# Hybrid encoder step: who casts the weights' high part in the FoX and delta groups

## The chip, the cores and the metric

The kernel runs on one core of one Trainium2 chip. The metric is device time in microseconds of one execution; the kernel before takes 3208.89 us, the median of three runs (3205.90 to 3210.63).

## The reference

One inference step through two layers of a trunk with three parallel branches. There are 1024 prompt tokens and 64 tokens of a running stream, 1088 columns in all, of 1024 features. Each layer does this (cut):

```python
h = rmsnorm(x, norm_w) * (1.0 + scale) + shift      # scale, shift, gate from the conditioning
proj = h @ w_in                                     # one wide projection
o_ret  = rmsnorm(retention(rotary(rq), rotary(rk), rv)) * silu(rz)
o_fox  = softmax(fq fk^T / 8 + cumulative log forget, causal) fv * silu(fz)
q, k, v = silu(causal_conv(gq, gk, gv)); q, k = l2norm(q), l2norm(k)
o_gdn  = rmsnorm(gated_delta_rule(q, k, v, g, beta)) * silu(gz)
br = each branch @ w_branch;  x = x + gate * (sum(br * sigmoid(mg)) @ w_out)
```

A final RMSNorm follows the second layer. All is in float32. The projection is what fills TensorE.

## The kernel before, in words

Features lie in the 128 partitions, tokens in the free dimension. The wide projection is cut into blocks of 128 output columns, 77 a layer. A block is 1024 x 128 weights, loaded by DMA into one of six slots of `wraw` (128 x 1024 floats). To keep float32 accuracy with TensorE's one-pass float32 format, each operand is split in a high part (the value rounded to that format, by a cast) and a low part (the value less the high part); a product is three matmuls: high by high, high by low, low by high (`three`, L246 to L250). The activations `hs` are split once a layer. A weight block is split into `ws`, which has two places, used in turn: block b goes to place (b + 1) % 2, where block b - 2 was.

`split_block` (L298) does both halves on GpSimd: it waits until the slot is loaded, casts (L302), waits for its own cast, subtracts (L304) and adds one to `split_ready`. What calls it waits first until TensorE has done the block before the last, on `proj_done`, which counts blocks in thirds: 1088 columns are three segments, each a PSUM bank, an "entry" of eight turns of three matmuls. `await_split` lets TensorE begin a block, and lets the SP queue load into a slot again (`load_ahead`, five blocks ahead).

A layer runs as a row of programs with a barrier of all engines between them: a norm phase, two retention groups, four FoX groups (two heads each, L940), four delta groups (one head each, L1232), a merge. In each group TensorE projects six or seven blocks and does the attention work of two heads or of one; its program is written out by hand: `turns(fill, n)` puts n turns of projection between two pieces of attention work. A group's first block was split by the group before, its last split is that of the next group's first block. ScalarE takes each entry out of PSUM (`take`, `take_into`, `take_raw`, L280 to L296) and adds one to `evacuated`; TensorE has two banks for entries, so it begins entry n only when entry n - 2 has been taken.

On ScalarE a FoX group copies q and k, takes the first block's three entries, and then goes through nine query tiles: two Exp (L1136), then as many takes (`taken(m)`) as TensorE's fill has made ready. GpSimd's program there is a split, four additions of the mask into `fd` (L1031, L1034), and the other splits. VectorE does maxima, copies of probabilities and outputs.

A delta group begins with a causal convolution of k, q and v, x = 1, 0, 2, on tiles of SBUF. VectorE copies three columns of history for each (L1643) and clears some corners (`cleared`); ScalarE multiplies by the first tap (`tap`, L1501, one instruction for the prompt and one for the stream); VectorE adds the other three (L1658, six instructions for each x). ScalarE then does silu (L1507), square (L1511), and TensorE sums the squares over the features with a matrix of ones (L329) into a ring of five banks; ScalarE reads these sums with Ln (L1525) and makes the inverse root by Exp (L1575, L1579), VectorE scales (L1671). In between ScalarE takes the entries of the first block, which is v. `kept(m)` takes the later entries, at places written out between the levels and steps. GpSimd's program is: split of block first + 1; `kdc` (L1339); split of first + 2; products for beta and the decay (L1344, L1345); masks of four levels (L1348); two memsets; q times the decay (L1354); and the splits of first + 3 to first + 6.

Of the kernel before, what the change touches and what calls it, by code (L numbers as in the profile page):

```python
# [22 lines left out]
F32 = mybir.dt.float32  # L23
F32R = mybir.dt.float32r
ALU = mybir.AluOpType
# [16 lines left out]
N_BLOCKS = 77  # L42
# [71 lines left out]
LOADS = {}  # L114
# [6 lines left out]
def build(nc, A, O):  # L121
    with ExitStack() as ctx:
# [163 lines left out]
        def take_into(act, e, s, first_bank, banks, buf):  # L286

            act.wait_ge(proj_done, e + 1)
            for u, c, w in RAW_SEGS[s]:
                ins = act.activation(buf[:, u:u + w], ps[:, first_bank + e % banks, c:c + w], ACT.Copy)  # L290
            ins.then_inc(evacuated, 1)

        def take_raw(act, e, e0, first_bank, banks):

            x, s = divmod(e - e0, 3)
            take_into(act, e, s, first_bank, banks, raw_qk[:, x, :])  # L296

        def split_block(pool, L, b):  # L298

            slot, to, n = slot_of(b), (b + 1) % 2, L * N_BLOCKS + b + 1  # L300
            pool.wait_ge(slot_loaded[slot], 16 * LOADS[L, b])
            pool.tensor_copy(ws[:, to, 0], wraw[:, slot]).then_inc(split_hi, 1)  # L302
            pool.wait_ge(split_hi, n)
            pool.tensor_tensor(ws[:, to, 1], wraw[:, slot], ws[:, to, 0].bitcast(F32), ALU.subtract)\  # L304
                .then_inc(split_ready, 1)
# [634 lines left out]
        def fox_group(L, g, ph):  # L940
# [61 lines left out]
            with nc.Block() as block:  # L1002
# [22 lines left out]

                @block.gpsimd
                def _(pool):
                    split_block(pool, L, first + 1)
                    pool.wait_ge(hist_loaded, 16)
                    for h in range(2):  # L1030
                        pool.tensor_tensor(fd[:, h, 0:8, :], Q4(fk[:, h, 0:SEQ]),  # L1031
                                           causal.unsqueeze(1).to_broadcast([P, 8, P]), ALU.add)\
                            .then_inc(level_mask, 1)
                        pool.tensor_tensor(fd[:, h, 8, 0:DEC], fk[:, h, SCAN_OFF:FKEYS], causal[:, 0:DEC],  # L1034
                                           ALU.add).then_inc(level_mask, 1)
                    split_blocks(pool, L, first, [3, 6, 9, 12, 15, 18])

                @block.tensor
                def _(pe):
# [68 lines left out]

                @block.scalar
                def _(act):  # L1110
                    for x, dst in enumerate((qT, kT)):
                        for i, (u, a, w) in enumerate(PIECES):
                            b = SCAN_OFF if x == 1 and i == 1 else a
                            act.activation(dst[:, b:b + w], raw_qk[:, x, u:u + w], ACT.Copy).then_inc(act_took, 1)
                    for s, (a, w) in enumerate(SEGS):
                        take(act, s, B0, NB, vT[:, a:a + w])

                    def taken(m):

                        if m < 3:  # L1120
                            a, w = SEGS[m]
                            take(act, 3 + m, B0, NB, zs[:, a:a + w], ACT.Silu)
                        elif m < 9:
                            a, w = SEGS[m % 3]
                            take(act, 3 + m, B0, NB, gbuf[m // 3 - 1][:, a:a + w])
                        else:
                            take_raw(act, 3 + m, 12, B0, NB)

                    took = 0
                    for t in range(9):  # L1130
                        rows = P if t < 8 else DEC
                        n = sum(b[1] for b in blocks_of(t))
                        for h in range(2):
                            s = 2 * t + h
                            act.wait_ge(exps, s + 1)
                            act.activation(lg[0:rows, h, 0:n], lg[0:rows, h, 0:n], ACT.Exp,  # L1136
                                           bias=mx[0:rows, s, 2:3], accum_out=mx[0:rows, s, 3:4])\
                                .then_inc(probs, 1)
                        while took < filled(t) // 8:
                            taken(took)  # L1140
                            took += 1
                    for m in range(took, 15):
                        taken(m)
# [88 lines left out]
        def delta_group(L, g, ph):  # L1232
# [70 lines left out]
            with nc.Block() as block:  # L1303
# [30 lines left out]

                @block.gpsimd
                def _(pool):
                    split_block(pool, L, first + 1)
                    pool.wait_ge(params_loaded, 80)
                    pool.tensor_tensor(kdc.unsqueeze(2), Q4(Grow)[:, :, P - 1:P], gcol.unsqueeze(2),  # L1339
                                       ALU.subtract).then_inc(decays, 1)  # L1340
                    pool.wait_ge(proj_done, 3)
                    split_block(pool, L, first + 2)
                    pool.wait_ge(exps, 1)
                    pool.tensor_tensor(brow, brow, E, ALU.mult).then_inc(beta_decay, 1)  # L1344
                    pool.tensor_tensor(Q4(E), Q4(E), tiles_of(upper), ALU.mult).then_inc(beta_decay, 1)  # L1345
                    pool.wait_ge(diag_ready, 1)
                    for i in range(len(SMALL)):
                        pool.tensor_tensor(LMc[i], LTc, small_of(2 + i), ALU.mult).then_inc(level_mask, 1)  # L1348
                    pool.wait_ge(bank_ready, 6)
                    pool.memset(XT, 0.0).then_inc(level_mask, 1)  # L1350
                    pool.memset(Q4(X)[0:64, :, 32:64], 0.0).then_inc(level_mask, 1)
                    pool.wait_ge(bank_ready, 12)
                    pool.wait_ge(exps, 3)
                    pool.tensor_tensor(qT, qT, Grow, ALU.mult).then_inc(decays, 1)  # L1354
                    pool.wait_ge(proj_done, 6)
                    split_block(pool, L, first + 3)
                    for b in range(4, DELTA_N + 1):
                        pool.wait_ge(proj_done, 3 * b - 3)
                        split_block(pool, L, first + b)

                @block.tensor
                def _(pe):
# [134 lines left out]
                def _(act):  # L1497
# [15 lines left out]
                    def kept(m):  # L1513

                        a, w = SEGS[m % 3]
                        if m < 9:
                            take(act, 3 + m, B0, NB, (zs, *gbuf)[m // 3][:, a:a + w])
                        else:
                            take_raw(act, 3 + m, 12, B0, NB)

                    def roots_of(x, first):

# [31 lines left out]

                    act.wait_ge(cleared, 9)
                    tap(1)
                    tap(0)
                    take_into(act, 0, 0, B0, NB, ub[2])
                    silu(1, 1)
# [7 lines left out]
                    silu(0, 2)  # L1567
                    square(0, 2)
                    take_into(act, 2, 2, B0, NB, ub[2])
                    act.wait_ge(evacuated, 3)  # L1570
                    tap(2)
                    roots_of(1, 0)
# [556 lines left out]
```

## Time and profile before

| | us |
|---|---|
| median of three runs | 3208.89 |
| the profiled execution, its own time | 3208.62 |
| span, first to last instruction | 3206.2 |
| VectorE busy | 1095.6 |
| ScalarE busy | 1017.2 |
| GpSimd busy | 799.8 |
| mean granted clock of TensorE | 0.985 |

The span is what the trace covers; the execution's own time is 2.4 us longer. PE is TensorE's matmuls, PEld its weight loads, DVE is VectorE, ACT is ScalarE, POOL is GpSimd, SP issues the DMAs. In timelines times count from the span's start; equal instructions in a row are merged, "x4" is their number, and a bracket is idle time of the engine ahead of the instruction, with what ended it; PEq or POOLq there is the engine's sequencer, at a barrier. L and a number is the line in the kernel before. A FoX group lasts some 112 us and a delta group some 114; the eight of each kind run the same program.

### The profile page before, as it was taken

What the parts mean: (1) busy time and instruction counts of PE and PEld (TensorE: products, weight loads), DVE (VectorE), ACT (ScalarE), POOL (GpSimd) and SP (SyncE); (2) the same over time, 40 slices, a digit from 0 to 9 for tenths busy, and PEclk for the clock granted to TensorE, in tenths of its full rate; (3) what the DMA queues carried; (4) which work ended last, traced back from release to release, by engine and by line L of the source; (5) the groups of instructions that cost most, each with busy time, mean ns of one, the idle gap of its engine ahead of it and who ended that gap; (6) DMA issues with size and microseconds to landing.
All of it is one profiled execution on the core that took longest, in us unless ns stands there. A gap on an engine that the chain in (4) does not pass through costs nothing. (4 is left out here: it accounts for less than half of the span.)

```text
span 3206.2 us, 55431 instructions
## 1 busy us (share of the span) xinstructions
PE 3006.2 (94%) x23900; PEld 2694.3 (84%) x23900; DVE 1095.6 (34%) x2533; ACT 1017.2 (32%) x1826; POOL 799.8 (25%) x520
## 2 busy tenths in 40 slices
PE   5899999999999999999989999999999999999996
PEld 2887888888888898999857888888888898899995
DVE  1412133343524433155143212333344424422631
ACT  2211333223434544222041214233225534531201
POOL 0121222212323322432112112122213323323320
PEclk9899999999999999999989999999999999999998
DMA  7212122212112111253442202112212212123324
GB/s 269 74 36 93 57 75 81 91 39 89 57 52 56 58 46 55 97 179 97 145 151 86 92 30 97 52 71 82 95 35 64 59 52 56 59 85 137 130 97 166
DMA packets 109890, 275.92 MB, mean 86 GB/s; under 512 B 38288, under 2 KB 44560, under 8 KB 108496
## 3 DMA queue, kind: packets, MB, share of 16 engines
q1 hardware_dynamic: 109648, 272.39, 25.0%
q8 instruction: 189, 3.10, 0.4%
q14 instruction: 53, 0.43, 0.0%
HBM read 214.75 MB, written 62.05 MB: 86 GB/s over the span
## 5 line engine op out<-in xcount | busy, mean ns | idle before, releaser
L248 PE MATMUL ps<-sb_h_split,sb_w_split 128*128 128x364 f32 (+1 forms) x3312 | 1180.1, 356 | 57.5 <-PEq L221 29.8
L249 PE MATMUL ps<-sb_h_split,sb_w_split 128*128 128x364 f32 (+1 forms) x3312 | 1091.4, 330 | 0.0
L250 PE MATMUL ps<-sb_h_split,sb_w_split 128*128 128x364 f32 (+1 forms) x3312 | 1091.0, 329 | 0.0
L248 PEld LDWEIGHTS ps<-sb_h_split,sb_w_split 128*128 128x128 f32 x3312 | 627.5, 189 | 125.7 <-issue 79.9
L302 POOL CAST sb_w_split<-sb_w_raw 128x1024 fp32r<-128x1024 f32 x154 | 166.7, 1082 | 2001.4 <-PE ps L250 1659.8
L249 PEld LDWEIGHTS ps<-sb_h_split,sb_w_split 128*128 128x128 f32 x3312 | 628.6, 190 | 6.4
L250 PEld LDWEIGHTS ps<-sb_h_split,sb_w_split 128*128 128x128 f32 x3312 | 626.1, 189 | 0.1
L304 POOL TENSOR_TENSOR sb_w_split<-sb_w_raw,sb_w_split 128x1024 fp32r<-128x1024 f32 x154 | 370.2, 2404 | 12.3
L1195 DVE COPY sb_fox<-ps 128x512 f32<-128x512 f32 (+3 forms) x208 | 109.0, 541 | 330.9 <-PE ps L1086 330.4
L290 ACT ACTIVATE sb_raw_qk<-ps 128x364 f32<-128x364 f32 (+2 forms) x176 | 64.5, 393 | 328.2 <-PE ps L250 328.2
L1136 ACT ACTIVATE sb_fox<-sb_fox 128x128 f32<-128x128 f32 (+5 forms) x144 | 111.2, 773 | 94.0 <-DVE sb_fox L1173 93.8
L284 ACT ACTIVATE sb_fox<-ps 128x364 f32<-128x364 f32 (+1 forms) x96 | 45.5, 474 | 296.3 <-PE ps L250 296.3
L249 PE MATMUL ps<-sb_h_split,sb_wb_split 128*128 128x364 f32 (+1 forms) x384 | 125.8, 328 | 0.0
L248 PE MATMUL ps<-sb_h_split,sb_wb_split 128*128 128x364 f32 (+1 forms) x384 | 125.7, 327 | 0.0
L250 PE MATMUL ps<-sb_h_split,sb_wb_split 128*128 128x364 f32 (+1 forms) x384 | 125.7, 327 | 0.0
L1086 PE MATMUL ps<-sb_masks,sb_fox 128*128 128x128 f32 (+1 forms) x656 | 105.9, 268 | 0.0
L1167 DVE CUSTOM_DVE_ANT_0 sb_fox<-ps,sb_fox 128x128 f32<-128x128 f32 x144 | 39.9, 277 | 167.9 <-PE ps L1052 124.7
L1086 PEld LDWEIGHTS ps<-sb_masks,sb_fox 128*128 128x128 f32 (+1 forms) x656 | 79.7, 139 | 14.9 <-issue 6.6
L1052 PE MATMUL ps<-sb_fox 64*128 64x512 f32 (+3 forms) x448 | 88.8, 503 | 0.0
L1163 DVE CUSTOM_DVE_ANT_0 sb_fox<-ps,sb_fox 128x256 f32<-128x256 f32 (+7 forms) x128 | 86.3, 674 | 0.0
L1097 PE MATMUL ps<-sb_fox 128*64 128x128 f32 (+2 forms) x1312 | 84.6, 272 | 1.4 <-DVE sb_fox L1195 1.3
L248 PE MATMUL ps<-sb_w_split,sb_h_split 128*128 128x256 f32 x288 | 84.5, 294 | 0.0
(263 smaller groups left out, 4381.5 us busy)
## 6 DMA issues: line engine op xcount, KB each, us to landing
sb_w_raw<-in_wblk SPq DMA_DIRECT2D x154, 512.0 KB, 4.7
sb_raw_qk<-scratch_gate SPq DMA_DIRECT2D x24, 544.0 KB, 3.6
sb_fox<-scratch_fcum SPq DMA_DIRECT2D x8, 1600.0 KB, 7.1
sb_w_raw<-in_wbr SPq DMA_DIRECT2D x48, 256.0 KB, 4.1
sb_w_raw<-in_adaw SPq DMA_DIRECT2D x20, 512.0 KB, 15.9
sb_norm_layer<-scratch_x SPq DMA_DIRECT2D x8, 1088.0 KB, 9.1
scratch_gate<-sb_fox SPq DMA_DIRECT2D x16, 544.0 KB
scratch_gate<-sb_delta SPq DMA_DIRECT2D x16, 544.0 KB
```

Source lines behind the costliest of these rows:

```text
L248: pe.matmul(out, w_hi, x_hi, start=first, stop=False)
L249: pe.matmul(out, w_hi, x_lo, start=False, stop=False)
L250: return pe.matmul(out, w_lo, x_hi, start=False, stop=last)
L290: ins = act.activation(buf[:, u:u + w], ps[:, first_bank + e % banks, c:c + w], ACT.Copy)
L302: pool.tensor_copy(ws[:, to, 0], wraw[:, slot]).then_inc(split_hi, 1)
L304: pool.tensor_tensor(ws[:, to, 1], wraw[:, slot], ws[:, to, 0].bitcast(F32), ALU.subtract)\
L1052: mm = pe.matmul(ps[0:rows, 2 * h + a // 512, 0:w], qT[64 * h:64 * h + 64, P * t:P * t + rows], kT[64 * h:64 * h + 64, lo + a:lo + a + w], ...
L1086: mm = pe.transpose(ps[0:w, b, P * j:P * j + rows], lg[0:rows, h, (c + j) * P:(c + j) * P + w], ident[0:rows, 0:rows])
L1097: pe.matmul(ps[64 * h:64 * h + 64, b, 0:rows], V[0:w, vt, 64 * h:64 * h + 64], PT[0:w, h, P * c:P * c + rows], start=(c == 0), stop=(c == ...
L1136: act.activation(lg[0:rows, h, 0:n], lg[0:rows, h, 0:n], ACT.Exp, bias=mx[0:rows, s, 2:3], accum_out=mx[0:rows, s, 3:4])\
L1163: dve.tensor_tensor_reduce(out=lg[0:rows, h, 0:n], in0=src[:, 0:n], in1=fk[0:rows, h, lo:lo + n], scale=0.125, scalar=-3e38, op0=ALU.subtr ...
L1195: ins = dve.tensor_copy(dst[:, 0:full, 0:rows], src[:, 0:full, 0:rows])
```

## The change

In FoX and delta groups the split is shared. ScalarE does the cast (`split_high`), GpSimd waits for it on `split_hi` and subtracts (`split_low`). GpSimd no longer waits for `proj_done`; ScalarE's cast stands in its program behind the take of the last entry of the block that used the place: for first + 3 to first + 6 after m = 2, 5, 8, 11. The cast of first + 1 stands at the start of the FoX group and, in the delta group, between the taps of k and q; that of first + 2 behind the first block's last take. Norm, retention and merge keep `split_block`.

```diff
+        def split_high(act, L, b):
+
+            slot, to = slot_of(b), (b + 1) % 2
+            act.wait_ge(slot_loaded[slot], 16 * LOADS[L, b])
+            act.activation(ws[:, to, 0], wraw[:, slot], ACT.Copy).then_inc(split_hi, 1)
+
+        def split_low(pool, L, b):
+
+            slot, to, n = slot_of(b), (b + 1) % 2, L * N_BLOCKS + b + 1
+            pool.wait_ge(split_hi, n)
+            pool.tensor_tensor(ws[:, to, 1], wraw[:, slot], ws[:, to, 0].bitcast(F32), ALU.subtract)\
+                .then_inc(split_ready, 1)
...
 # FoX, GpSimd
-                    split_block(pool, L, first + 1)
+                    split_low(pool, L, first + 1)
...
-                    split_blocks(pool, L, first, [3, 6, 9, 12, 15, 18])
+                    for b in range(2, FOX_N + 1):
+                        split_low(pool, L, first + b)
...
 # FoX, ScalarE
+                    split_high(act, L, first + 1)
                     for x, dst in enumerate((qT, kT)):
...
                         take(act, s, B0, NB, vT[:, a:a + w])
+                    split_high(act, L, first + 2)
...
                             take_raw(act, 3 + m, 12, B0, NB)
+                        if m % 3 == 2 and m < 12:
+                            split_high(act, L, first + 3 + m // 3)
...
 # delta, GpSimd
-                    split_block(pool, L, first + 1)
+                    split_low(pool, L, first + 1)
                     pool.wait_ge(params_loaded, 80)
...
-                    pool.wait_ge(proj_done, 3)
-                    split_block(pool, L, first + 2)
+                    split_low(pool, L, first + 2)
...
-                    pool.wait_ge(proj_done, 6)
-                    split_block(pool, L, first + 3)
+                    split_low(pool, L, first + 3)
                     for b in range(4, DELTA_N + 1):
-                        pool.wait_ge(proj_done, 3 * b - 3)
-                        split_block(pool, L, first + b)
+                        split_low(pool, L, first + b)
...
 # delta, ScalarE
                             take_raw(act, 3 + m, 12, B0, NB)
+                        if m % 3 == 2 and m < 12:
+                            split_high(act, L, first + 3 + m // 3)
...
                     tap(1)
+                    split_high(act, L, first + 1)
                     tap(0)
...
                     take_into(act, 2, 2, B0, NB, ub[2])
+                    split_high(act, L, first + 2)
                     act.wait_ge(evacuated, 3)
                     tap(2)
```

## Rows read from the trace of the kernel before

**Rows 1.** The page: busy us (share of the span) xinstructions of each engine

```profile
PE 3006.2 (94%) x23900; PEld 2694.3 (84%) x23900; DVE 1095.6 (34%) x2533; ACT 1017.2 (32%) x1826; POOL 799.8 (25%) x520
```

**Rows 2.** Waits of PE: engine, line <- releaser: us in total, times, longest

```profile
PE ps L708 <- DVE sb_ret L888: 14.4, 4, 4.3
PE ps L329 <- ACT sb_delta L1525: 14.1, 8, 1.8
```

**Rows 3.** Lines of GpSimd: xcount | busy us, mean ns | idle before <- releasers

```profile
L304 POOL TENSOR_TENSOR sb_w_split<-sb_w_raw,sb_w_split 128x1024 fp32r<-128x1024 f32 x154 | 370.2, 2404 | 12.3
L302 POOL CAST sb_w_split<-sb_w_raw 128x1024 fp32r<-128x1024 f32 x154 | 166.7, 1082 | 2001.4 <-PE ps L250 1659.8 <-POOLq L221 260.0 <-DMA sb_w_raw<-in_wblk 81.4
```

**Rows 4.** Timeline of ScalarE, second delta group: start, us, instruction [idle before <- releaser]

```profile
958.19 2.67 ACT L1501 ACTIVATE sb_delta<-sb_raw_qk,sb_delta_small 128x1024 f32<-128x1024 f32 x4 [2.77 <-DVE sb_delta L1649]
...
964.33 1.12 ACT L1507 ACTIVATE sb_delta<-sb_delta 128x1088 f32<-128x1088 f32 x1 [1.80 <-DVE sb_delta L1658]
...
971.63 0.51 ACT L290 ACTIVATE sb_delta<-ps 128x296 f32<-128x296 f32 x2
972.17 1.39 ACT L1501 ACTIVATE sb_delta<-sb_delta,sb_delta_small 128x1024 f32<-128x1024 f32 x2
...
974.87 2.83 ACT L1525 ACTIVATE sb_delta<-ps,sb_consts 128x364 f32<-128x364 f32 x6
```

**Rows 5.** Timeline of PE in the same group, at L329

```profile
975.49 0.87 PE L329 MATMUL ps<-sb_delta,sb_masks 128*128 128x360 f32 x2 [1.76 <-ACT sb_delta L1525]
```

**Rows 6.** Timeline of VectorE in the same group

```profile
956.48 1.10 DVE L1643 COPY sb_raw_qk<-sb_delta_small 128x3 f32<-128x3 f32 x2 [5.92 <-PEq L221]
957.50 0.16 DVE L1643 COPY sb_delta<-sb_delta_small 128x3 f32<-128x3 f32 x1
...
959.69 9.03 DVE L1658 SCALAR_TENSOR_TENSOR sb_delta<-sb_raw_qk,sb_delta_small,sb_delta 128x1024 f32<-128x1024 f32 x12 [1.54 <-ACT sb_delta L1501]
...
980.16 1.29 DVE L1671 TENSOR_TENSOR sb_delta<-sb_delta 128x1088 f32<-128x1088 f32 x1 [2.05 <-ACT sb_delta L1575]
...
988.95 0.46 DVE L1685 TENSOR_TENSOR sb_delta<-sb_delta,sb_masks 128x288 f32<-128x288 f32 x1
989.45 0.94 DVE L1686 TENSOR_TENSOR sb_delta<-sb_masks,sb_delta 128x288 f32<-128x288 f32 x1
```

**Rows 7.** Timeline of GpSimd in the same group

```profile
956.45 1.04 POOL L302 CAST sb_w_split<-sb_w_raw 128x1024 fp32r<-128x1024 f32 x1 [11.69 <-POOLq L221]
...
968.75 1.04 POOL L302 CAST sb_w_split<-sb_w_raw 128x1024 fp32r<-128x1024 f32 x1 [3.19 <-PE ps L250]
...
989.00 3.56 POOL L1348 TENSOR_TENSOR sb_delta<-sb_delta,sb_masks 128x288 f32<-128x288 f32 x4 [1.08 <-DVE sb_delta L1682]
```

**Rows 8.** Timeline of GpSimd in the first norm phase: a subtract

```profile
104.69 3.39 POOL L304 TENSOR_TENSOR sb_w_split<-sb_w_raw,sb_w_split 128x1024 fp32r<-128x1024 f32 x1
```

**Rows 9.** Timeline of VectorE in the first norm phase, the same moment

```profile
104.17 1.65 DVE L612 SCALAR_TENSOR_TENSOR sb_norm_layer<-sb_norm_layer 96x1152 f32<-96x1152 f32 x1
```

**Rows 10.** Lines of ScalarE by form: two copies of this width | busy us, mean ns

```profile
L1114 ACT ACTIVATE sb_fox<-sb_raw_qk 128x1024 f32<-128x1024 f32 x16 | 16.9, 1054 | 8.4 <-PEq L221 8.4
...
L1928 ACT ACTIVATE sb_h_split<-sb_h_split 128x1088 fp32r<-128x1088 f32 x16 | 16.4, 1099 | 17.8 <-DMA sb_h_split<-scratch_o 17.8
```

**Rows 11.** Timeline of ScalarE in the second fox group: holes behind the places

```profile
510.40 0.47 ACT L284 ACTIVATE sb_fox<-ps 128x364 f32<-128x364 f32 x1 [2.02 <-PE ps L250]
...
519.52 0.40 ACT L1136 ACTIVATE sb_fox<-sb_fox 128x128 f32<-128x128 f32 x1 [0.67 <-DVE sb_fox L1173]
...
560.62 0.94 ACT L1136 ACTIVATE sb_fox<-sb_fox 128x768 f32<-128x768 f32 x1 [2.16 <-DVE sb_fox L1173]
```

**Rows 12.** Timeline of ScalarE, second delta group, behind the last of the four takes

```profile
1058.17 0.28 ACT L1614 ACTIVATE sb_delta<-ps 128x128 f32<-128x128 f32 x1 [1.52 <-PE ps L1490]
```

**Rows 13.** Windows: length, busy us of PE, PEld, DVE, ACT, POOL, granted clock, DMA

```profile
270.50:273.90 3.40, 3.40 (x19) 3.40 (x17) 3.30 (x7) 0.00 (x0) 0.00 (x0) 0.50 1.03 412
...
1707.00:1712.00 5.00, 5.00 (x44) 5.00 (x43) 4.86 (x8) 0.00 (x0) 0.00 (x0) 1.00 1.03 415
```

## Prediction

> **What bounds the kernel now.** I read the busy times first, then PE's waits, then the timelines of one stage. PE is busy 94% of the span [rows 1]; it sets the time, so an edit counts only where it makes PE wait, or ends a wait of PE. GpSimd sits idle 2001.4 us ahead of its weight casts, most of it until PE has finished with the buffer [rows 3], and the waits of PE name no GpSimd instruction of the weight split at all: half a split is taken from an engine that nobody waits for. What PE does wait for in the edited stages is ScalarE, once in each of the eight delta groups: at L329 for the Ln of L1525, 14.1 us in all, 8 times, 1.8 us at most [rows 2]. L329 sums squares over the features; its sixth bank comes free only when ScalarE has read the first. So the front of a delta group is a chain on ScalarE and VectorE, and PE stands at its end [rows 5]. I follow the second group; L1501, L1525 and L1643 come round in all eight.
>
> In that front [rows 4]: tap(1) and tap(0) start at 958.19; silu(1) at 964.33 has waited 1.80 us for VectorE's convolution; the last piece of the first block is taken at 971.63, tap(2) follows at 972.17, and the first Ln at 974.87 lets PE go on at 975.49. From silu(1) to that Ln no row of ScalarE has an idle time behind it: the engine is at work without a hole. Whatever is put into this stretch, or delays its beginning, moves PE by the same amount, and behind it all engines of the group are moved together.
>
> **Part 1: GpSimd's cast goes from the group's start.** After the barrier GpSimd casts at 956.45 for 1.04 us [rows 7]. VectorE's first copy, three elements wide, starts at 956.48; the two copies together take 1.10 us, and a third, alike, takes 0.16 [rows 6]. It ran only when the cast had ended: the two engines block each other. With the cast gone that copy takes what its fellow takes, some 0.15, and the chain (cleared, tap(1), convolution) starts 0.88 us earlier. Bounds: 0 (the first copy after a barrier is long for another reason) to 0.94 (1.10 less 0.16). I take 0.88.
>
> **Part 2: the subtract now falls into the convolution.** Today both halves of the split of block first+1 are over by about 959.9 (956.45 + 1.04 + 2.40) [rows 3, 7], as the convolution begins at 959.69 [rows 6]. After, tap(1) starts at 957.31 and lasts 1.34 (half of the 2.67 of both taps); the cast of first+1 follows it on ScalarE to about 959.7, and only then may GpSimd subtract. By then the convolution has begun, 1.50 us behind tap(1)'s start as now, at 958.8: twelve L1658 instructions in a row, 9.03 us [rows 6], all operands in SBUF. What happens then the trace shows in two places. In the norm phase a scalar_tensor_tensor of VectorE, the same operation, held the very same subtract: started at 104.69, it took 3.39 instead of 2.40 us [rows 3, 8], the VectorE row having ended at 104.17 + 1.65 = 105.82 [rows 9]; from there the subtract ran 2.26 us. And where GpSimd queues behind one VectorE instruction it goes before the next: L1685 takes 0.46, L1686 of the same size takes 0.94, behind the L1348 that started at 989.00 [rows 6, 7]. So the subtract waits for the running L1658, takes its 2.26 us at its end, and the next L1658 stands still for as long. Bounds: 0, if back-to-back VectorE instructions never let it in, and 2.40. I take 2.26, because both places show blocking and no row shows VectorE passing a GpSimd that waited. Today the subtract's tail reaches some 0.2 us into the first L1658; I count 0.09 for it. conv(1), and with it silu(1), come -0.88 - 0.09 + 2.26 = 1.29 us later than now. ScalarE's own cast of first+1 costs nothing here: 1.05 us inside the hole of 1.80 us before silu(1). conv(0) ends 1.29 us later too, and silu(0), which needs it, is due as much later on ScalarE, so the order of who waits for whom stays.
>
> The Trainium skill, SBUF — State Buffer, section "SBUF: two separate sides", says that the pair of ports which VectorE and GpSimd share is a lock held for a full instruction and that the loser blocks entirely instead of getting a share. By it the whole subtract is lost to the convolution, as in the rows; were the ports shared half and half, the loss would be about half, 1.1 us, and the whole change 9 us. The same skill, Perfetto Trace Analysis, section "GPSIMD Engine Instruction", warns that a GpSimd span in a profile is unreliable; by it the 2.40 us would not be trusted, and the bound from VectorE's end (2.26) is the one that does not rest on a GpSimd span alone.
>
> **Part 3: the cast of first+2 goes into the chain.** It stands between the take at 971.63 and tap(2) at 972.17, which now follow with 0.03 us between them [rows 4]: no cover at all. ScalarE's price for such a cast: 128x1088 from f32 to fp32r takes 1099 ns, a plain 128x1024 copy 1054 ns [rows 10], so 1.05 us alone; neighbours on ScalarE overlap a little. Bounds: 0.72 (the slope between the two rows, 45 ns for 64 columns, on 1024 columns, all fixed time hidden) and 1.05. I take 0.95. No table load comes with it: the copies around it have none. GpSimd's subtract of first+2 then delays conv(2) by about 1 us; VectorE's next task, L1671, comes after 2.05 us of idle time now [rows 6], so that is hidden.
>
> **Part 4: the other casts.** In a delta group four more follow the takes of m = 2, 5, 8, 11. The shortest hole behind these is 1.52 us, before L1614 at 1058.17 [rows 12]: 1.05 fits. In a fox group, the first cast stands ahead of the copies, behind which ScalarE is idle 2.02 us; first+2 comes where 0.67 us is idle, so that the first Exp (519.52) is 0.4 late; PE reads it only when its transposes of V, four more projection turns and the next scores have gone by; the rest meet holes of 2.16 us or more [rows 11]. Fox groups: 0. If that cover were gone, 0.4 us in eight groups would be 3 us. Removed waits: GpSimd no longer waits for PE, but for ScalarE's cast, which stands behind the same takes; what is queued behind on GpSimd (kdc, the masks, qT) is due later than the subtract. PE begins block first+1 when the first is done, about 968.7, where GpSimd stops waiting for PE [rows 7]; the subtract is over near 962.4. Loads on SP's queue wait for the subtract, five blocks ahead: nothing.
>
> **Sum.** 1.29 + 0.95 = 2.24 us in each of 8 groups: 17.9 us. The profiled execution took 3208.62 us (span 3206.2 and 2.4 around it); the median of the runs is 3208.89. 3208.6 + 17.9 = 3226.5.
>
> **Rivals.** (a) VectorE keeps its ports through the convolution and the subtract waits for its end. Then silu(1) comes 0.97 earlier, the second cast adds 0.95: nothing left, 3208.4; the ends of Part 3 give 3206.6 to 3209.3. For it: the convolution is one unbroken run; against it: L1686 behind L1348 [rows 6, 7]. (b) Faster: the freed port counts and the second cast finds a hole. Place: L1643, price -0.97 in 8 groups, 3200.9; it decides if ScalarE's chain waits somewhere between 964.33 and 972.17 for VectorE, so that the cast of first+2 lies in that wait. Against it: no idle time on ScalarE there. (c) PE's clock falls as well. PE's wait grows from 1.76 to about 4 us. In the retention groups PE waited four times for VectorE, 14.4 us in all, and in the stretch behind one of these waits (270.5) the granted clock was 0.50, which is 1.2 GHz, for 3.4 us; behind another (1707) it stayed at 1.00, 2.4 GHz [rows 2, 13]. A fall costs half of 3.4, 1.7 us; in all 8 groups 13.6 us: 3240; in half of them 3233. The Trainium skill, TensorE: Matmul & The Clock Gate, Part 1, has it that activity is what keeps the clock up and idling lets it go; no delta group here shows a fall. (d) The change doesn't do what it says, PE waiting for a late subtract: at most a few us at first+1, excluded by the 6 us above.
>
> **Chances.** The forecast 0.67, (a) 0.16, (b) 0.08, (c) 0.09, (d) with the forecast. A difference under 0.2%, 6.4 us, can't be told from none: slower 0.76, within it 0.16, faster 0.08. The bounds of the parts give per group -0.94 - 0.09 + 0.72 = -0.31 to 2.40 + 1.05 = 3.45 us, so 3206 to 3236. The range that holds 8 in 10: 3209 to 3237; the forecast's own is 3219 to 3232.
>
> **What would show it.** In the profile after: PE's wait at L329 near 4 us, eight times; the first L1643 near 0.15 us; one short L1658 (64 columns) of about 2.4 us in each group; a ScalarE row of 96 casts of some 1.05 us; fox groups of unchanged length. The prediction is wrong if L329's wait stays below 2 us, or if the convolution isn't interrupted.

## The result, and the profile after

The changed kernel takes 3221.99 us, the median of eight runs (3219.39 to 3229.14); eight runs of the kernel before beside it have a median of 3207.39. The ratio is 1.0047, with a 95% interval of [1.0037, 1.0057], so 11.9 to 18.3 us slower, 15.1 by the ratio (the two medians differ by 14.6). The forecast was 3226.5, 17.9 slower. The profiled execution took 3220.62 us with a span of 3218.5, 12.3 more than that of before.

Lines have moved: L329, L1501, L1525, L1643, L1658, L1671 are now L342, L1516, L1542, L1662, L1677, L1690. L302, in the kernel before GpSimd's cast, is now ScalarE's; L308 is the subtract of `split_low`, L315 the cast of `split_block`. The page's busy row, to be held against [rows 1]:

```profile
PE 3015.9 (94%) x23900; PEld 2705.9 (84%) x23900; DVE 1113.0 (35%) x2533; ACT 1106.0 (34%) x1922; POOL 700.6 (22%) x424
```

ScalarE is busy 88.8 us longer with 96 instructions more, GpSimd 99.2 us less with 96 fewer. PE's 9.7 us more are not more work (23900 instructions as before); products take longer at the lower clock told below. The page's groups of the weight split (xcount | busy us, mean ns | idle before), against [rows 3]:

```profile
L308 POOL TENSOR_TENSOR sb_w_split<-sb_w_raw,sb_w_split 128x1024 fp32r<-128x1024 f32 x96 | 230.4, 2400 | 1322.8 <-ACT sb_w_split L302 1322.8
L315 POOL CAST sb_w_split<-sb_w_raw 128x1024 fp32r<-128x1024 f32 x58 | 66.4, 1146 | 836.1 <-PE ps L250 695.0
...
L302 ACT ACTIVATE sb_w_split<-sb_w_raw 128x1024 fp32r<-128x1024 f32 x96 | 101.5, 1057 | 8.6 <-PEq L221 8.5
```

The 96 casts of some 1.05 us are there. GpSimd's subtract for them, L308, now sits idle for ScalarE's cast and nothing else, which is harmless in itself. What PE waits for, against [rows 2]:

```profile
PE ps L342 <- ACT sb_delta L1542: 24.1, 8, 3.0
...
PE ps L342 <- ACT sb_delta L1526: 3.8, 8, 0.5
```

At the place that bounds the front of a delta group PE waits 24.1 us where it waited 14.1. It also waits there for one more row of ScalarE (L1526, the square of q), for which it did not wait before. 27.9 in all is 3.49 a group; the prediction said near 4.

Now the second delta group. In both kernels VectorE's first copy comes right behind the barrier, at 956.48 before [rows 6] and at 957.59 after; times below count from there. ScalarE, against [rows 4]:

```profile
958.44 1.39 ACT L1516 ACTIVATE sb_delta<-sb_raw_qk,sb_delta_small 128x1024 f32<-128x1024 f32 x2 [1.91 <-DVE sb_delta L1668]
959.74 1.05 ACT L302 ACTIVATE sb_w_split<-sb_w_raw 128x1024 fp32r<-128x1024 f32 x1
...
966.64 1.12 ACT L1522 ACTIVATE sb_delta<-sb_delta 128x1088 f32<-128x1088 f32 x1 [2.92 <-DVE sb_delta L1677]
...
973.95 0.51 ACT L290 ACTIVATE sb_delta<-ps 128x296 f32<-128x296 f32 x2
974.35 1.06 ACT L302 ACTIVATE sb_w_split<-sb_w_raw 128x1024 fp32r<-128x1024 f32 x1
975.29 1.38 ACT L1516 ACTIVATE sb_delta<-sb_delta,sb_delta_small 128x1024 f32<-128x1024 f32 x2
...
977.99 2.83 ACT L1542 ACTIVATE sb_delta<-ps,sb_consts 128x364 f32<-128x364 f32 x6
```

Tap(1) comes at 0.85 (before 958.19 - 956.48 = 1.71): 0.86 earlier. Silu(1) comes at 9.05 (before 7.85): 1.20 later, having waited 2.92 us for VectorE instead of 1.80. Tap(2) comes at 17.70 (before 15.69) and the first Ln at 20.40 (before 18.39): both 2.01 later. So the second cast added 2.01 less 1.20, 0.81. The rows show how: the cast starts 0.40 behind the take's start, while in the kernel before tap(2) started 0.54 behind it. Tap(2) reads what the take writes and needs its end, the cast doesn't, and so 0.14 of the cast lies beside the take. VectorE, against [rows 6], and GpSimd, against [rows 7]:

```profile
957.59 0.24 DVE L1662 COPY sb_raw_qk<-sb_delta_small 128x3 f32<-128x3 f32 x2 [5.91 <-PEq L221]
957.74 0.16 DVE L1662 COPY sb_delta<-sb_delta_small 128x3 f32<-128x3 f32 x1
...
959.94 11.10 DVE L1677 SCALAR_TENSOR_TENSOR sb_delta<-sb_raw_qk,sb_delta_small,sb_delta 128x1024 f32<-128x1024 f32 x12 [1.53 <-ACT sb_delta L1516]
976.71 5.43 DVE L1677 SCALAR_TENSOR_TENSOR sb_delta<-sb_delta,sb_delta_small 128x1024 f32<-128x1024 f32 x6 [5.66 <-ACT sb_delta L1516]
983.27 1.29 DVE L1690 TENSOR_TENSOR sb_delta<-sb_delta 128x1088 f32<-128x1088 f32 x1 [1.14 <-ACT sb_delta L1594]
```

```profile
960.86 2.63 POOL L308 TENSOR_TENSOR sb_w_split<-sb_w_raw,sb_w_split 128x1024 fp32r<-128x1024 f32 x1 [14.01 <-ACT sb_w_split L302]
...
975.48 2.35 POOL L308 TENSOR_TENSOR sb_w_split<-sb_w_raw,sb_w_split 128x1024 fp32r<-128x1024 f32 x1 [8.74 <-ACT sb_w_split L302]
```

The two first copies take 0.24 instead of 1.10: GpSimd is not there. The convolution's row of twelve takes 11.10 instead of 9.03. The twelve one by one, first stretch only (by form: xcount | busy us, mean ns):

```profile
L1677 DVE SCALAR_TENSOR_TENSOR sb_delta<-sb_raw_qk,sb_delta_small,sb_delta 128x1024 f32<-128x1024 f32 x2 | 2.6, 1286 | 1.6 <-ACT sb_delta L1516 1.5
L1677 DVE SCALAR_TENSOR_TENSOR sb_delta<-sb_raw_qk,sb_delta_small,sb_delta 128x64 f32<-128x64 f32 x1 | 2.4, 2433 | 0.0
```

The 64-column ones of the kernel before, in the same stretch:

```profile
L1658 DVE SCALAR_TENSOR_TENSOR sb_delta<-sb_raw_qk,sb_delta_small,sb_delta 128x64 f32<-128x64 f32 x3 | 0.8, 277 | 0.0
```

The 64-column instruction took 2433 ns; its like before took 277. Each of the eight delta groups has one such instruction, of 2427 to 2433 ns. GpSimd was ready at 960.86, while the first L1677 ran; when that ended, at about 961.2, GpSimd went first and the next L1677 stood still until the subtract ended at 963.49. The Trainium skill, SBUF — State Buffer, section "SBUF: two separate sides", calls the ports that the two engines share an exclusive lock; the rows agree, 2433 against 277 ns.

PE in the same group, against [rows 5]; L1391 are the products behind the scaling of k and of q, L1384 the transposes ahead of the level stage, which begins with small products of 32 rows:

```profile
974.09 1.49 PE L342 MATMUL ps<-sb_delta,sb_masks 128*128 128x364 f32 x4 [0.47 <-ACT sb_delta L1526]
978.60 1.57 PE L342 MATMUL ps<-sb_delta,sb_masks 128*128 128x360 f32 x2 [3.02 <-ACT sb_delta L1542]
...
985.79 2.17 PE L1391 MATMUL ps<-sb_delta 128*128 128x128 f32 x18
...
994.66 0.33 PE L1384 MATMUL ps<-sb_masks,sb_delta 128*128 128x128 f32 x1 [0.82 <-DVE sb_delta L1710]
```

The same places in the kernel before, where L1376 are the products and L1369 the transposes:

```profile
981.51 2.27 PE L1376 MATMUL ps<-sb_delta 128*128 128x128 f32 x18 [0.16 <-DVE sb_delta L1671]
...
985.47 2.27 PE L1376 MATMUL ps<-sb_delta 128*128 128x128 f32 x18 [0.70 <-DVE sb_delta L1671]
...
991.53 0.33 PE L1369 MATMUL ps<-sb_masks,sb_delta 128*128 128x128 f32 x1 [0.91 <-DVE sb_delta L1691]
```

After the change PE goes on at L342 21.01 us from the first copy (before 975.49 - 956.48 = 19.01), 2.00 late. Windows behind that wait, and in the last delta group (length; busy us of PE, PEld, DVE, ACT, POOL; granted clock, DMA share, GB/s):

```profile
978.40:981.80 3.40, 3.20 (x9) 2.67 (x10) 3.33 (x5) 3.38 (x7) 0.00 (x0) 0.50 0.86 336
981.80:985.20 3.40, 3.40 (x22) 3.40 (x22) 1.63 (x3) 3.39 (x5) 0.47 (x1) 1.00 0.64 261
2784.00:2790.80 6.80, 6.00 (x18) 5.47 (x19) 5.56 (x7) 6.15 (x11) 0.03 (x1) 0.50 0.88 307
```

The stretch behind that wait in the kernel before:

```profile
975.50:978.90 3.40, 3.40 (x19) 3.17 (x20) 2.57 (x4) 3.38 (x6) 0.00 (x0) 1.00 0.66 236
```

For 3.4 us behind the wait the granted clock is 0.50, 1.2 GHz; before, it was 1.00 there. Such a fall comes with this wait in seven of eight delta groups, one of them, at 2784.0, of 6.8 us; the first group has none. The first products of the group (L1391, 985.79) are 28.20 us from the first copy, 3.17 later than before (981.51); but the L1384 at 994.66 is 37.07 from it, 2.02 later than its fellow (991.53, 35.05). What the fall adds at the products, 1.17 us, is gone by the level stage.

The FoX groups keep their length: the six distances between the starts of neighbouring ones differ from before by -0.48 to 0.12 us.

### The profile page after: what moved, and what is told of

Its sections match the earlier page's. It is cut to its first block and busy times, and to the rows that moved or that the text cites. A ratio compares the mean times of both kernels' runs of the same rounds, so it can differ in the third digit from the quotient of the medians.

```text
span 3218.5 us, 55351 instructions
## 1 busy us (share of the span) xinstructions
PE 3015.9 (94%) x23900; PEld 2705.9 (84%) x23900; DVE 1113.0 (35%) x2533; ACT 1106.0 (34%) x1922; POOL 700.6 (22%) x424
## 5 line engine op out<-in xcount | busy, mean ns | idle before, releaser
L308 POOL TENSOR_TENSOR sb_w_split<-sb_w_raw,sb_w_split 128x1024 fp32r<-128x1024 f32 x96 | 230.4, 2400 | 1322.8 <-ACT sb_w_split L302 1322.8
L315 POOL CAST sb_w_split<-sb_w_raw 128x1024 fp32r<-128x1024 f32 x58 | 66.4, 1146 | 836.1 <-PE ps L250 695.0
L302 ACT ACTIVATE sb_w_split<-sb_w_raw 128x1024 fp32r<-128x1024 f32 x96 | 101.5, 1057 | 8.6 <-PEq L221 8.5
L1677 DVE SCALAR_TENSOR_TENSOR sb_delta<-sb_raw_qk,sb_delta_small,sb_delta 128x1024 f32<-128x1024 f32 x96 | 87.7, 961 | 13.4 <-ACT sb_delta L1516 12.3
L1066 PE MATMUL ps<-sb_fox 64*128 64x512 f32 (+3 forms) x448 | 88.8, 503 | 0.0
```

The costliest lines, as they stand in the source:

```text
L302: act.activation(ws[:, to, 0], wraw[:, slot], ACT.Copy).then_inc(split_hi, 1)
L1066: mm = pe.matmul(ps[0:rows, 2 * h + a // 512, 0:w], qT[64 * h:64 * h + 64, P * t:P * t + rows], kT[64 * h:64 * h + 64, lo + a:lo + a + w], ...
L1677: ins = dve.scalar_tensor_tensor(c[:, b:b + w], u[:, a + j:a + j + w], cw[:, 4 * x + j:4 * x + j + 1], c[:, b:b + w], ALU.mult, ALU.add)
```

## The experiments

"Shift" is how much later than before PE's first matmul of the level stage comes, from the group's barrier, summed over the eight delta groups of one profile; "at L329" is the shift of that place in one group, the median of the eight. Differences in us are the ratio less 1, times the median of the kernel before that ran beside it. Lines have other numbers in each run. In all but e3, e6 and e7 ScalarE's casts count on a semaphore of their own; the diffs show only the order of the work. The last three runs start from the kernel before, the others from the changed one. A second run of the changed kernel, e7, has no ratio and is told below.

| run | ratio | us | at L329 | shift, 8 groups |
|---|---|---|---|---|
| the change | 1.0047 [1.0037, 1.0057] | +15.1 | +2.0 | +16.8 |
| e1_second_back | 1.0034 [1.0022, 1.0047] | +10.9 | +1.27 | +11.1 |
| e2_first_back | 1.0034 [1.0021, 1.0047] | +10.9 | +0.81 | +6.6 |
| e3_subtract_after_conv | 0.9996 [0.9987, 1.0004] | -1.3 | -0.15 | -1.1 |
| e4_late_and_second_back | 0.9982 [0.9973, 0.9991] | -5.8 | -0.94 | -7.5 |
| e5_only_hidden | 1.0002 [0.9993, 1.0011] | +0.6 | 0.00 | +0.1 |
| e6_second_twice | 1.0086 [1.0072, 1.0100] | +27.6 | +2.94 | +26.2 |
| e8_first_alone | 0.9976 [0.9967, 0.9986] | -7.7 | -0.95 | -6.8 |
| e9_second_alone | 1.0022 [1.0014, 1.0031] | +7.1 | +0.81 | +6.5 |
| e10_first_alone_at_once | 1.0031 [1.0019, 1.0044] | +9.9 | +1.27 | +10.2 |

**e1_second_back**: GpSimd does the whole split of block first + 2 again.

```diff
 # delta, GpSimd
-                    split_low(pool, L, first + 2)
+                    pool.wait_ge(proj_done, 3)
+                    split_block(pool, L, first + 2)
 # delta, ScalarE
-                    split_high(act, L, first + 2)
```

> In the delta groups GpSimd does the whole split of block first+2 again, after the first block's last entry; all else as in the changed kernel. Theory (interrupted convolution 1.19 us at silu(1), plus ScalarE's second cast 0.81 us at tap(2), both moving PE one for one): the first Ln comes 1.2 us later than in the kernel before instead of 2.0, and the time is 8 x 1.2 = 9.5 us above the kernel before, ratio 1.0030. Rival 'convolution alone' (the second cast is hidden): stays at the changed kernel's +14.6, ratio 1.0046. Rival 'clock' (all of the 14.6 us are the seven falls of PE's clock seen behind the longer waits, 1.7 us each): with a wait of some 2.5 us fewer falls; with none of them ratio 1.000, and in any case the time goes with their number.

It is 10.9 us slower than before, its shift 11.1. What is left of the change is the interruption of the convolution, less the earlier start. The time alone does not rule the rivals out: 1.0046 lies in its interval, and so do the five falls of the clock in this run, at 1.7 us each. The 1.27 us at L329 does: it is there in the three groups without a fall too.

**e2_first_back**: the same for block first + 1; first + 2 stays with ScalarE.

```diff
 # delta, GpSimd
-                    split_low(pool, L, first + 1)
+                    split_block(pool, L, first + 1)
 # delta, ScalarE
-                    split_high(act, L, first + 1)
```

> In the delta groups GpSimd does the whole split of block first+1 again, at the group's start; all else as in the changed kernel. Theory: the first copy of VectorE is blocked for 1.0 us as before, no short L1658 of 2.4 us is left, silu(1) comes when it came before, and only the second cast's 0.81 us moves Ln and PE: 8 x 0.81 = +6.5 us over the kernel before, ratio 1.0020. Rival 'convolution alone': ratio 1.000. Rival 'clock': ratio by the number of falls, 1.7 us each, whatever the wait is.

At L329 the shift is 0.81 in every group, to 0.01, the second cast's price. The time is 10.9 us longer, more than 8 x 0.81 = 6.5, and the interval reaches down to 6.7 only; e9 below was made for this.

**e3_subtract_after_conv**: the changed kernel, but GpSimd holds its first subtract back until the convolution of k and q is done.

```diff
 # delta, GpSimd
+                    pool.wait_ge(conv_done, 2)
                     split_low(pool, L, first + 1)
```

> As the changed kernel, but GpSimd's subtract of first+1 in the delta groups waits until VectorE has done the convolutions of k and q. Theory: the freed first copy now counts alone, silu(1) 0.96 us earlier than in the kernel before; the second cast gives 0.81 back; Ln 0.15 earlier, 8 x -0.15 = -1.2 us, ratio 0.9996. PE may wait 0.2 us for block first+1, which its later wait at the Ln absorbs. Rival 'casts alone' (what costs is ScalarE's work, not the blocking): stays at +14.6, ratio 1.0046. Rival 'late subtract': PE now waits for first+1, 1 us or more in each group, and the ratio is above 1.002.

The loss is gone. VectorE, GpSimd, and the wait of PE at L342 in that run:

```profile
956.60 0.24 DVE L1663 COPY sb_raw_qk<-sb_delta_small 128x3 f32<-128x3 f32 x2 [5.92 <-PEq L221]
...
958.94 8.94 DVE L1678 SCALAR_TENSOR_TENSOR sb_delta<-sb_raw_qk,sb_delta_small,sb_delta 128x1024 f32<-128x1024 f32 x12 [1.53 <-ACT sb_delta L1517]
```

```profile
967.96 2.37 POOL L308 TENSOR_TENSOR sb_w_split<-sb_w_raw,sb_w_split 128x1024 fp32r<-128x1024 f32 x1 [22.09 <-DVE sb_delta L1678]
```

```profile
PE ps L342 <- ACT sb_delta L1543: 12.6, 8, 1.6
```

The convolution takes 8.94 us: 2.16 less than in the changed kernel and 0.09 less than before, where the subtract's tail still reached into it. The subtract starts when the convolution is over, and PE waits 12.6 us for the Ln, less than before although the second cast is still in ScalarE's chain.

**e4_late_and_second_back**: both edits, e1's and e3's.

```diff
 # delta, GpSimd
+                    pool.wait_ge(conv_done, 2)
                     split_low(pool, L, first + 1)
...
-                    split_low(pool, L, first + 2)
+                    pool.wait_ge(proj_done, 3)
+                    split_block(pool, L, first + 2)
 # delta, ScalarE
-                    split_high(act, L, first + 2)
```

> Both: the subtract of first+1 behind the two convolutions, and the whole split of first+2 on GpSimd again. Theory: silu(1), tap(2) and the Ln all 0.96 us earlier than in the kernel before, PE's wait at L342 0.8 instead of 1.76 us, 8 x -0.96 = -7.7 us, ratio 0.9976, faster than both kernels. Rival 'PE takes its next wait': the waits at the products and levels behind it grow by what the Ln gives, ratio 1.000. Rival 'late subtract': above 1.000, PE waiting for first+1.

PE is 0.94 us early in each group, and the kernel is faster than before: 0.9982 [0.9973, 0.9991].

**e5_only_hidden**: first + 1 and first + 2 of the delta groups back on GpSimd; the other 80 casts stay with ScalarE (e1's and e2's diffs together).

```diff
 # delta, GpSimd
-                    split_low(pool, L, first + 1)
+                    split_block(pool, L, first + 1)
...
-                    split_low(pool, L, first + 2)
+                    pool.wait_ge(proj_done, 3)
+                    split_block(pool, L, first + 2)
 # delta, ScalarE
-                    split_high(act, L, first + 1)
...
-                    split_high(act, L, first + 2)
```

> In the delta groups GpSimd does the whole splits of first+1 and first+2 again, as in the kernel before; the casts behind m = 2, 5, 8, 11 and all those of the FoX groups stay on ScalarE (80 of 96). Theory: these lie in holes of ScalarE; Ln of L1543's kind and PE's wait there as in the kernel before, FoX groups of the same length, ratio 1.000. Rival 'ScalarE's load' (each moved cast costs something): 80 of 96 casts stay, so most of the +14.6 us stays, ratio near 1.004.

Nothing moves: 0.03 us at most at L329 in any group, ratio 1.0002. Its busy row and the wait:

```profile
PE 3003.8 (94%) x23900; PEld 2693.2 (84%) x23900; DVE 1095.5 (34%) x2533; ACT 1092.5 (34%) x1906; POOL 717.0 (22%) x440
```

```profile
PE ps L353 <- ACT sb_delta L1554: 14.2, 8, 1.8
```

ScalarE is 75 us busier than before and GpSimd 83 us less, and PE's wait is the 14.1 of [rows 2] to 0.1. Those 80 casts cost nothing and bring nothing that the rows or the time show.

**e6_second_twice**: the changed kernel with one more cast ahead of that of first + 2; its result goes to the low half, which the subtract then overwrites.

```diff
 # delta, ScalarE, behind the first block's last take
+                    act.wait_ge(slot_loaded[slot_of(first + 2)], 16 * LOADS[L, first + 2])
+                    act.activation(ws[:, (first + 3) % 2, 1], wraw[:, slot_of(first + 2)], ACT.Copy)
                     split_high(act, L, first + 2)
```

> As the changed kernel, with one more cast of the same size on ScalarE ahead of that of first+2 in each delta group (its result is written over). Theory: the Ln moves by one more start-to-start distance of casts, 0.95 us, and PE one for one: Ln 2.95 to 3.0 later than in the kernel before, 8 x 0.95 = +7.6 us over the changed kernel, ratio to the kernel before 1.007. Rival 'slack': PE's later waits absorb a part, ratio 1.0046 to 1.006. Rival 'clock': the wait of some 4 us brings a fall of PE's clock in all eight groups, longer ones among them, and what they cost comes on top: 1.009 or more.

```profile
PE ps L342 <- ACT sb_delta L1542: 31.7, 8, 4.0
...
PE ps L342 <- ACT sb_delta L1526: 3.8, 8, 0.5
```

The wait for the Ln grows from 24.1 to 31.7, 0.95 a group: a cast behind another cast costs all of its start-to-start time, where the first hid 0.14. The clock falls behind the wait in all eight groups. In the four where the fall lasts 3.4 us PE comes to the level stage 2.95 to 2.98 late; in the four where it lasts 6.8 us, 3.40 to 3.68. So a long fall costs 0.4 to 0.7 us, a short one nothing that is left there. The four long falls add 2.5 us in all, which puts the time above the theory's 1.007 and near the rival's 1.009: each was right in part.

**e7_changed_again**: the changed kernel once more, for its trace; no edit.

> The changed kernel once more, unedited, one profile. Theory: the first Ln 2.0 us later than in the kernel before in each of the eight delta groups, to a tenth; the length of the level stage behind it (fifty small matmuls at a time, PE's 'issue' waits) differs from profile to profile by a us and more in single groups, so that the sum over the eight groups lies between +11 and +20 us. Rival 'given back': the level stage gives back 3.4 us again, because PE's longer wait lets its queue fill; the sum is again 13.

One run, 3221.73 us. The falls are in all eight groups (one of 6.8 us); the shift is 2.0 in seven groups and 2.7 in that one, 16.7 in all. It is the trace of the changed kernel over again, but for the level stages: they give back 1.4 us and not 3.4, so the groups are some 15 us longer in all, as the theory had it.

**e8_first_alone**: the kernel before, with first + 1 cast by ScalarE between the taps and subtracted behind the convolution, and nothing else.

```diff
 # delta, GpSimd
-                    split_block(pool, L, first + 1)
+                    pool.wait_ge(conv_done, 2)
+                    split_low(pool, L, first + 1)
 # delta, ScalarE
                     tap(1)
+                    split_high(act, L, first + 1)
                     tap(0)
```

> The kernel before, with one thing of the change: in the delta groups ScalarE casts first+1 between the taps, and GpSimd's subtract of it waits until VectorE has done the convolutions of k and q. Theory: all that the faster variant gains comes from VectorE's first copy, no longer blocked at the group's start: Ln 0.95 us earlier, 8 x -0.95 = -7.6 us, ratio 0.9976, as the variant that shares all other splits too. Rival 'the hidden casts help': GpSimd relieved of 80 casts is part of that gain, so this one is slower than it by a few us, ratio 0.999.

This is the lowest ratio: 3201.28 us against 3208.76, faster than both kernels, though its interval and e4's overlap. Silu(1) in the second delta group, and the wait of PE:

```profile
960.16 1.12 ACT L1530 ACTIVATE sb_delta<-sb_delta 128x1088 f32<-128x1088 f32 x1 [0.77 <-DVE sb_delta L1682]
```

```profile
PE ps L351 <- ACT sb_delta L1548: 5.5, 7, 0.8
```

Silu(1) waits 0.77 us for VectorE instead of 1.80, with ScalarE's cast ahead of it, and PE's wait shrinks to 0.8. That is 0.86 and 0.09 us, the start that GpSimd no longer holds up and the tail of its subtract. In the first group the clock fell right behind the barrier and the gain there is 0.20; the first groups of e9 and e10 have such a fall as well.

**e9_second_alone**: the kernel before, with first + 2 cast by ScalarE, and nothing else.

```diff
 # delta, GpSimd
-                    pool.wait_ge(proj_done, 3)
-                    split_block(pool, L, first + 2)
+                    split_low(pool, L, first + 2)
 # delta, ScalarE
                     take_into(act, 2, 2, B0, NB, ub[2])
+                    split_high(act, L, first + 2)
```

> The kernel before with one edit: ScalarE casts block first + 2 of each delta group behind the first block's last take, GpSimd subtracts; every other cast stays on GpSimd. Theory (the two costs add): ScalarE's first Ln and PE at L329 come 0.81 us later in each of 8 groups, as where the first cast alone was put back; PE is 6.5 us behind at the level stages, and the time is 6.5 us longer (ratio 1.0020, between 1.0010 and 1.0030). Rival (the run with the first cast put back was 10.9 us slower, which its shift of 6.6 us doesn't explain, so the second cast has a further cost of some 4 us that PE's front doesn't show): 10.9 us, ratio 1.0034. Rival (the 80 other casts give something back that hides part): more than 11 us.

```profile
972.16 0.51 ACT L299 ACTIVATE sb_delta<-ps 128x296 f32<-128x296 f32 x2
972.56 1.06 ACT L311 ACTIVATE sb_w_split<-sb_w_raw 128x1024 fp32r<-128x1024 f32 x1
973.50 1.38 ACT L1522 ACTIVATE sb_delta<-sb_delta,sb_delta_small 128x1024 f32<-128x1024 f32 x2
```

```profile
960.22 9.02 DVE L1680 SCALAR_TENSOR_TENSOR sb_delta<-sb_raw_qk,sb_delta_small,sb_delta 128x1024 f32<-128x1024 f32 x12 [1.53 <-ACT sb_delta L1522]
```

```profile
PE ps L351 <- ACT sb_delta L1546: 19.0, 8, 2.6
```

7.1 us slower, as its shift of 6.5 has it. The convolution is the old one (9.02), the take, cast and tap stand as in the changed kernel (0.40 and 0.94 apart), and PE's longest wait is 2.6 = 1.76 + 0.81. So the second cast has no further price, and why e2's median lies 4 us above its shift stays open; in the other nine rows of the table the shift lies within the interval of the time.

**e10_first_alone_at_once**: e8 without its wait for the convolution.

```diff
 # delta, GpSimd
-                    pool.wait_ge(conv_done, 2)
                     split_low(pool, L, first + 1)
```

> The kernel before with one edit: ScalarE casts block first + 1 of each delta group between the taps, GpSimd subtracts as soon as that is done, within the convolution; every other cast stays on GpSimd. Theory: the start gains 0.87 us, the interruption costs 2.07; silu(1), the first Ln and PE at L329 come 1.2 to 1.27 us later in each of 8 groups, 9.6 to 10.2 us in all: ratio 1.0031 (1.0021 to 1.0041), against 0.9976 for the same edit with the subtract held back behind the convolution. Rival (the held-back version gains for another reason than the convolution's freedom, such as the order of GpSimd's later work): under 3 us slower, ratio below 1.001.

One line makes 17.6 us between e8 (-7.7) and e10 (+9.9). VectorE and GpSimd:

```profile
955.38 0.24 DVE L1666 COPY sb_raw_qk<-sb_delta_small 128x3 f32<-128x3 f32 x2 [5.95 <-PEq L230]
...
957.74 11.87 DVE L1681 SCALAR_TENSOR_TENSOR sb_delta<-sb_raw_qk,sb_delta_small,sb_delta 128x1024 f32<-128x1024 f32 x12 [1.54 <-ACT sb_delta L1523]
```

```profile
958.65 2.63 POOL L317 TENSOR_TENSOR sb_w_split<-sb_w_raw,sb_w_split 128x1024 fp32r<-128x1024 f32 x1 [15.01 <-ACT sb_w_split L311]
...
967.67 1.86 POOL L324 CAST sb_w_split<-sb_w_raw 128x1024 fp32r<-128x1024 f32 x1 [3.40 <-PE ps L259]
```

The subtract at 958.65 stands in the convolution, and since that now lasts longer, GpSimd's cast of first + 2 falls into its end as well: 1.86 us instead of 1.04, and the row of twelve takes 11.87. ScalarE's silu of q, which needs that end (957.74 + 11.87 = 969.61), starts at 969.64, some 0.05 us later than the chain ahead of it would have it. That is why the parts do not add up quite: 1.27 and 0.81 make 2.08, the whole change 2.00.

## Why the prediction was right

The likeliest case came, by its own mechanism, and each term can be held against what it measured, per delta group:

| term | predicted | measured | where |
|---|---|---|---|
| GpSimd's cast gone from the start | -0.88 | -0.86 | tap(1), 0.85 against 1.71 |
| tail of the old subtract gone | -0.09 | -0.09 | convolution in e3, 8.94 against 9.03 |
| subtract inside the convolution | +2.26 | +2.16 | convolution, 11.10 against 8.94 |
| second cast in ScalarE's chain | +0.95 | +0.81 | tap(2) less silu(1); e2, e9 |
| sum | 2.24 | 2.02 | PE at L342: 2.00 |

Two terms were mis-sized. The blocked instruction lost 2433 - 277 ns, 2.16 us, 0.10 less than the 2.26 taken from the norm phase [rows 8, 9]. The subtract itself ran 2.27 us past the end of the first L1677 (961.22 to 963.49), as priced; but the blocked instruction ended 0.08 us behind it, so that not all of that time was lost. And the cast was priced by the time between two instructions of one chain, while this one needs nothing of the take ahead of it; the lower bound of 0.72 allowed for that. Less the 0.02 by which the start gained less, the two make 0.22 x 8 = 1.8 of the 2.8 us between 17.9 and 15.1; the rest lies within the interval. The 0.09 for the old subtract's tail was put down without a working, so that it fits so well is no merit of the argument.

The costs put at nothing were nothing: the four later casts of a delta group and the casts of the FoX groups (e5), and the convolution of v, which GpSimd's second subtract lengthens from 4.51 to 5.43 us while VectorE's idle time ahead of the next task shrinks from 2.05 to 1.14. The convolution of v before:

```profile
973.59 4.51 DVE L1658 SCALAR_TENSOR_TENSOR sb_delta<-sb_delta,sb_delta_small 128x1024 f32<-128x1024 f32 x6 [4.87 <-ACT sb_delta L1501]
```

Rival (a), VectorE keeping its ports, fell at the 2433 ns row. Rival (b), faster by the free port, was wrong for this kernel but right for the place: L1643's gain is real, and e8 and e10 show that it was the moment of the first subtract, not the move of its cast, that turned it into a loss. Rival (c) came half true. The clock does fall, seven times in eight, but a fall was priced at 1.7 us and cost next to nothing. Before, PE waited 0.16 and 0.70 us for VectorE ahead of its two rows of products at 981.51 and 985.47; after, it comes late and waits for neither, and by the level stage it is as late as ScalarE's and VectorE's chain makes it, 2.0. The first delta group, which has no fall, shows the same from the other side. There PE still waits at both rows:

```profile
870.17 2.28 PE L1391 MATMUL ps<-sb_delta 128*128 128x128 f32 x18 [0.16 <-DVE sb_delta L1690]
...
874.14 2.28 PE L1391 MATMUL ps<-sb_delta 128*128 128x128 f32 x18 [0.71 <-DVE sb_delta L1690]
```

And it comes to the level stage 2.05 us late, while the six groups with a short fall are 1.96 to 2.04 late. Only the fall of 6.8 us outlasts that: 2.70.

What the prediction could not have told is the span of one execution: the profiled one is 12.3 us longer, although PE is 16.8 late at the level stages. The level stages of that execution took 3.4 us less in all than those of before; those of e2's took 5.0 more and those of e5's 0.2 more, with the same instructions. This differs from profile to profile of one kernel (the changed kernel's second profile: 1.4 less), so no edit explains it. Most of it is idle time of PE among the small products, where the profile names nothing that it waits for: 8.3 us before, 5.3 after, 12.1 in e2, 8.6 in e5. What sets it was not found.

## What to carry to other kernels

Work moved off an engine that nobody waits for can still cost, if what remains there moves into a stretch in which another engine uses the shared SBUF ports: ask not only how long the remaining instruction is, but when it will now start, and whether a VectorE row runs then. Holding a harmless instruction back by one wait can be worth more than the move itself (e10 to e8: 17.6 us by one line). And price a clock fall by the chain that follows it: here 3.4 us of PE at half clock cost nothing that was left at the level stage, because ScalarE and VectorE set the time up to there, and 6.8 us cost 0.4 to 0.7.

## What the runs showed of the hardware that was not expected

A GpSimd instruction that waits for the ports goes ahead of the next VectorE instruction even in an unbroken row of twelve, in each of the eight delta groups here. So a 64-column instruction can show 2433 ns instead of 277; the length of an instruction then tells of its neighbour.

PE's clock fell behind waits of a few microseconds although PE was busy nearly up to them and right after. By the idle time at the features' sums in a group, the groups with a fall at or right behind that wait are:

| idle time, us | groups with a fall |
|---|---|
| 1.6 to 1.8 (before, e3, e5) | 0 of 24 |
| 2.5 to 2.6 (e9; e2) | 3 of 7; 6 of 8 |
| 2.7 to 2.8 (e10; e1) | 5 of 7; 5 of 8 |
| 3.5 (the changed kernel's two profiles) | 7 of 8; 8 of 8 |
| 4.4 (e6) | 8 of 8 |

The first groups of e9 and e10, where PE came late after a fall at the barrier and waited 1.0 and 1.4 us, are left out; they have none. All these falls lasted 3.4 or 6.8 us. The Trainium skill, TensorE: Matmul & The Clock Gate, Part 1, has it that activity is what holds the clock up; the counts go that way, and the runs show besides that the same wait may or may not be followed by a fall.
